# Two gathered tables fetched row by row in turn, with rings of 10 and 9 rows

**Trace summary.** How to read it: one execution, slowest core, us unless ns; L and a number is a source line. 1 busy time by engine, 2 the same in 40 slices (tenths; PEclk the granted TensorE clock), 3 DMA queues, 4 the chain that set the end, 5 groups by cost and what they waited for, 6 DMA issues and landing times.

```text
span 2574.1 us, 21748 instructions
## 1 busy us (share of the span) xinstructions
PE 2024.0 (79%) x6744; PEld 1080.5 (42%) x6744; DVE 1657.1 (64%) x4007; ACT 524.1 (20%) x1321; POOL 1619.6 (63%) x1543
## 2 busy tenths in 40 slices
PE   5998768877887677996687898789777776858676
PEld 2555434433333233674364465436334342423233
DVE  2234576787687756678868746585756694666743
ACT  2261211211121112302212221232121111212011
POOL 0000477777677777667776756476777777777773
PEclk8999879988988888898798899889989897988888
DMA  7883499999999999999999989899999999999996
GB/s 291 327 334 123 161 406 400 409 403 407 410 408 386 410 388 383 396 376 362 340 386 362 385 329 384 309 384 359 411 387 410 409 381 395 380 358 388 393 409 245
DMA packets 248097, 938.62 MB, mean 365 GB/s; under 512 B 31344, under 2 KB 35824, under 8 KB 232624
## 3 DMA queue, kind: packets, MB, share of 16 engines
q0 software_dynamic: 221184, 805.40, 80.5%
q1 hardware_dynamic: 19248, 125.32, 12.4%
q10 hardware_dynamic: 7552, 6.51, 0.8%
HBM read 934.49 MB, written 2.63 MB: 364 GB/s over the span
## 4 chain that ended last, share of the span: by engine, by line
POOL 32%; PE 28%; DMA 16%; issue 12%; DVE 10%; ACT 1%; ACTq 1%; DVEq 0%; SPq 0%; POOLq 0%
POOL big L469 24%; PE psum L1001 16%; DMA big<-in_peer_u,idx 14%; POOL big L477 8%; PE psum L822 4%; DVE big L1380 3%; PE psum L843 2%; PE psum L884 1%; PE psum L787 1%; DMA big<-in_peer_v,idx 1%; PE psum L924 1%; PE psum L1038 1%; ACTq L505 1%; ACT diag L702 1%; PE psum L809 0%
## 5 line engine op out<-in xcount | busy, mean ns | idle before, releaser
L1001 PE MATMUL psum<-big,diag 128*128 128x512 f32 x2816 | 1319.1, 627 | 409.4 <-ACT diag L702 402.7
L1380 DVE SCALAR_TENSOR_TENSOR big<-big 128x1024 f32<-128x1024 f32 x768 | 933.9, 1225 | 554.8 <-DMA big<-in_peer_u,idx 534.7
L469 POOL DMA_INDIRECT big<-in_peer_u,idx x768 | 825.2, 1075 | 562.7 <-DVE flag L1212 286.4
L1001 PEld LDWEIGHTS psum<-big,diag 128*128 128x128 f32 x2816 | 559.5, 202 | 1119.0 <-issue 1067.3
L477 POOL DMA_INDIRECT big<-in_peer_v,idx x768 | 790.4, 1029 | 361.6 <-issue 194.0
L702 ACT ACTIVATE diag<-ident,wts 128x128 f32<-128x128 f32 x704 | 245.5, 394 | 471.3 <-PE psum L1001 453.8
L843 PE MATMUL psum<-big 128*128 128x384 f32 (+2 forms) x768 | 181.1, 397 | 29.4 <-ACT big L561 13.5
L692 ACT ACTIVATE tanh<-inner 128x16 f32<-128x16 f32 x48 | 10.3, 215 | 867.4 <-DVE inner L1388 867.4
L843 PEld LDWEIGHTS psum<-big 128*128 128x128 f32 x768 | 133.2, 200 | 81.6 <-issue 32.4
L822 PE MATMUL psum<-big 128*128 128x384 f32 x384 | 131.0, 501 | 9.8 <-DVE big L1459 6.5
L884 PE MATMUL psum<-big 128*128 128x256 f32 (+1 forms) x768 | 131.1, 331 | 3.3 <-DMA big<-in_gla_w_in 1.5
(11 more groups left out here) (186 smaller groups left out, 1284.4 us busy)
## 6 DMA issues: line engine op xcount, KB each, us to landing
big<-in_ada_w SPq DMA_DIRECT2D x48, 1024.0 KB, 7.0
big<-in_peer_wq SPq DMA_DIRECT2D x24, 1024.0 KB, 8.1
big<-in_gla_w_in SPq DMA_DIRECT2D x24, 1024.0 KB, 8.3
big<-in_peer_u,idx POOLq DMA_INDIRECT x768, 6.6
big<-in_peer_v,idx POOLq DMA_INDIRECT x768, 6.8
big<-in_rg_w_in SPq DMA_DIRECT2D x8, 1024.0 KB, 10.6
big<-in_gla_w_out SPq DMA_DIRECT2D x8, 1024.0 KB, 8.2
big<-in_rg_w_out SPq DMA_DIRECT2D x4, 1024.0 KB, 6.5
```

The lines of the kernel that those rows point to most:

```text
L469: pool.indirect_dma_start(ubuf[n % US], None, u_rows, bass.IndirectOffsetOnAxis(ap=idx[kept(g)][:, j:j + 1], axis=0)).then_inc(u_in[n % US ...
L1001: mm = pe.matmul(acc[t][:, half * 512:(half + 1) * 512], diag[k % DS][:, :], vbuf[n % VS][:, half * 512:(half + 1) * 512], start=False, st ...
L1380: dve.scalar_tensor_tensor(ubuf[n % US], ubuf[n % US], 0.5, x, ALU.mult, ALU.mult, accum_out=dot[:, j:j + 1]).then_inc(u_free, 1)
```

**Starting point.**

| | before |
|---|---|
| time, median of 3 runs | 2574.0 us (2571.99 to 2584.11) |
| the profiled execution: time, span | 2575.95 us, 2574.1 us |
| busy: TensorE, VectorE, GpSimd, ScalarE | 2024.0, 1657.1, 1619.6, 524.1 us |
| mean granted TensorE clock | 0.891 |
| indirect fetches | 768 of each table, 805.40 MB of 938.62 MB in all |
| HBM read over the span | 364 GB/s |

**Computes.**

```
sc, pos = lax.top_k(cand, PEER_TOPK);  eid = take_along_axis(cid, pos);  gate = softmax(sc)
ub  = jnp.take(u_tab, eid, axis=0)                           # first table
act = jax.nn.gelu(jnp.einsum('td,thkd->thk', xb, ub))
vb  = jnp.take(v_tab, eid, axis=0)                           # second table
out = jnp.einsum('thk,thkd->td', gb * act, vb)
```

**Modification.** GpSimd first issues block 0's 16 first-table rows; from then on it issues a second-table row of block g and a first-table row of block g+1 in turn. The rings become 10 rows for the first table and 9 for the second. VectorE's sums are described by a list `SIDE` with the same rows as before, and the waits that only counted TensorE's rows now count VectorE's too. The lists `AT` have new slot numbers.

```diff
-US, VS, DS = 8, 11, 8
-VECTOR_ROWS = (0, 2, 4, 6, 8, 10, 12, 14)
-ON_VECTOR = [TOPK * g + j for g in range(16, 24) for j in VECTOR_ROWS]
+US, VS, DS = 10, 9, 8
+SIDE = ((16, 24, (0, 2, 4, 6, 8, 10, 12, 14)),)
+ON_VECTOR = [TOPK * g + j for first, end, js in SIDE for g in range(first, end) for j in js]
...
 AT = {
...
+            for j in range(TOPK):
+                first_table(0, j)
             for g in range(NBLK):
                 for j in range(TOPK):
-                    first_table(g, j)
-                for j in range(TOPK):
                     second_table(g, j)
+                    if g + 1 < NBLK:
+                        first_table(g + 1, j)
...
                     last = g - 4 if g < 16 or g >= 28 else 12 + g % 4
                     dve.wait_ge(v_free, on_tensor((last + 1) * TOPK))
+                    if on_vector((last + 1) * TOPK):
+                        dve.wait_ge(side_done, on_vector((last + 1) * TOPK))
...
                 if g >= 3:
                     dve.wait_ge(sem("diag_ready"), on_tensor((g - 2) * TOPK))
+                    if on_vector((g - 2) * TOPK):
+                        dve.wait_ge(side_done, on_vector((g - 2) * TOPK))
```

More of the change, by code:

```diff
@@ L75, with sum_of, on_vector @@
 NBLK = len(BLOCKS)
+SUMS = []
+for _first, _end, _js in SIDE:
+    for _k, _t in enumerate(sorted({BLOCKS[_g][2] for _g in range(_first, _end)})):
+        SUMS.append((_first, _end, _t, _k))
+def sum_of(g):
+    return next(k for k, (first, end, t, part) in enumerate(SUMS) if first <= g < end and t == BLOCKS[g][2])
+FIRST_ROWS = {min(m for m in ON_VECTOR if sum_of(m // TOPK) == k): k for k in range(len(SUMS))}
 def on_tensor(n):
     return n - sum(m < n for m in ON_VECTOR)
+def on_vector(n):
+    return sum(m < n for m in ON_VECTOR)
 class Stream:
@@ L141 @@
     "PE": (
-        "QQQQQQQQQQQQSSSSSSSSSSSSSSSSSSSSSSSSSSSSSSSSSSSSSSSSSSSSSSSSSSSSSSSSSSSSSSSSSSSSSQQQQPQPQQQPPPPPQQPP"
-        "PPPPPQQPPPPPPPPPPPPPPPPPPPPPPPPPPPQPQPPPPQQQQQQQQQQQQSSSSQSQQQQQPPP",
[8 rows of a table removed]
-    "ACT": (
-        "SQQQQQQQQQQQQSSSSSSSSSSSSSSSSSSSSSSSSSSSSSSSSSSSSSSSSSSSPQQQQPQQPQPPPPPQPQPPPQPPQPPPPPPPPPPQQPPPPPPQ"
-        "QQQQQQQQQQQSSSQSSQSQQQQQPPPP",
[6 rows of a table removed]
+        "QQQQQQQQQQQQSSSSSSSSSSSSSSSSSSSSSSSSSSSSSSSSSSSSSSSSSSSSSSSSSSSSSSSSSSSSSSSSSSSSSQQQQQQQQPPPPPPPQQPP"
+        "PPPPPQQPPPPPPPPPPPPPPPPPPPPPPPPPPPQQPPPPPQQQQQQQQQQQQSSSSQQSQQQQPPP",
[8 rows of a table added]
+    "ACT": (
+        "SQQQQQQQQQQQQSSSSSSSSSSSSSSSSSSSSSSSSSSSSSSSSSSSSSSSSSSSPQQQQQQQPPPPPPPQPQPPPQPPQPPPPPPPPPPQQPPPPPPQ"
+        "QQQQQQQQQQQSQQSSSSSQQQQQPPPP",
[6 rows of a table added]
          864]),
     "DVE": (
-        "STTTTTTTTSSVVSVSVVVSVVSVVVVVVVVSSSVSSVVVVVVVSVVVVVVSSSSSVSSVSSSSVVSSVSSVVVSSSVSSSVSSVVVSSSVSSSVVVVSS"
-        "SVVSVVSVVVSVPVVTVVVVVVTPPPPPPPPPPPPPPPPPPPPPPPPPPPPPPPPPPTTSSSSSPPP",
[8 rows of a table removed]
+        "STTTTTTTTVVSVSSVSVSVVVSVVVVVVVSVSVVSVSVSVVVVVVSVVVVSVVSVVVSVSSSVSSVSVSSSVSSSVVVVSSSVSSSVSVVSSSSSVVSV"
+        "SVVSVVSVSVSSSPTTVVVVVVVPPPPPPPPPPPPPPPPPPPPPPPPPPPPPPPPPPTTSSSSSPPP",
[8 rows of a table added]
 }
@@ L268, in build @@
         vbuf = [part((US + i) * D, D) for i in range(VS)]
-        side = part(19 * D, D)
+        side = [part((19 - i) * D, D) for i in range(1)]
         glab = slab[4:6]
@@ L586, in mixer @@
                     g_end = {(1, 0): 16, (0, 0): 24, (1, 1): 40, (0, 1): 48}[w, i]
-                    if (w, i) == (0, 0):
-                        act.wait_ge(sem("side_added"), 1)
                     act.wait_ge(v_free, on_tensor(g_end * TOPK))
+                    added = sum(end <= g_end for first, end, t, part in SUMS)
+                    if added:
+                        act.wait_ge(sem("side_added"), added)
                     for k, b in enumerate(acc_banks[w]):
@@ L1004, in rows_of @@
                         mm.then_inc(v_free, 1)
[L1005 to L1011, removed]
+                    if j == TOPK - 1:
+                        for first, end, tile, part in SUMS:
+                            if g == end - 1:
+                                pe.wait_ge(side_done, on_vector(end * TOPK))
+                                for half in range(2):
+                                    mm = pe.matmul(acc[tile][:, half * 512:(half + 1) * 512], ident[:, :],
+                                                   side[part][:, half * 512:(half + 1) * 512], start=False, stop=True,
+                                                   skip_group_check=True)
+                                mm.then_inc(sem("side_added"), 1)
                     stages(n + 1)
@@ L1192, in choose @@
                     dve.wait_ge(sem("w_ready"), 24)
-                    dve.wait_ge(side_done, len(ON_VECTOR))
+                    dve.wait_ge(side_done, on_vector(24 * TOPK))
                 elif t and g >= 4:
@@ L1347, in second_row @@
                 g, j, k = n // TOPK, n % TOPK, ROW_AT[n]
+                total = side[SUMS[sum_of(g)][3]]
                 dve.wait_ge(v_in[n % VS], 16 * (n // VS + 1))
                 dve.wait_ge(sem("w_ready"), g + 1)
-                if k == 0:
-                    dve.tensor_scalar(side, vbuf[n % VS], wts[g % 3][:, j:j + 1], None, ALU.mult).then_inc(side_done, 1)
+                if n in FIRST_ROWS:
+                    used = [m + 1 for m in range(FIRST_ROWS[n]) if SUMS[m][3] == SUMS[FIRST_ROWS[n]][3]]
+                    if used:
+                        dve.wait_ge(sem("side_added"), used[-1])
+                    dve.tensor_scalar(total, vbuf[n % VS], wts[g % 3][:, j:j + 1], None, ALU.mult).then_inc(side_done, 1)
                 else:
                     dve.wait_ge(side_done, k)
-                    dve.scalar_tensor_tensor(side, vbuf[n % VS], wts[g % 3][:, j:j + 1], side, ALU.mult, ALU.add
+                    dve.scalar_tensor_tensor(total, vbuf[n % VS], wts[g % 3][:, j:j + 1], total, ALU.mult, ALU.add
                                              ).then_inc(side_done, 1)
```

**Outcome.** The edit cost 1.2% of the run time.

The changed kernel takes 2604.96 us (median of 10 runs, 2599.72 to 2633.67), the kernel before in the same comparison 2575.92 us (2569.98 to 2594.93): a ratio of 1.0119, 95% interval 1.0084 to 1.0155. It is 29 us slower; the forecast was 2540 us.

A forecast was written before the change was run, and what follows sets the result against it. The prediction took the DMA queues to bound the kernel once the fetches run. Regaining half of 77 us lost in dry stretches gave 2574 - 38 = 2536 us; it predicted 2540 us, range 2495 to 2588 us.

The forecast's parts named there:

- the pitch taken as a constant: GpSimd's issue from 500 to 750 us: 186 rows in 250 us, 1.34 us a row, used for the new order too.
- the stretch taken as full and safe: 500 to 750 us: the DMA queues are full there, share 1.02, 407 GB/s.
- That most ring waits would go: GpSimd's waits, 150.9 us for TensorE and 49.2 us for VectorE: nine or ten rows in turn cover 24 or 27 us.
- the stretches named as dry: 1150:1300, 1450:1600, 1600:1800 and 2200:2400, at 353 to 374 GB/s, lose 18, 16, 26 and 16 us against 407 GB/s.
- the 77 us that the dry stretches had lost: Four stretches between 1150 and 2400 us lose 77 us against 407 GB/s; half, 38 us, was taken as regained.
- The index wait: Sample's first to second layer: cover falls from 256 to 225 fetches, so GpSimd may wait 42 us for indices.
- the 2596 us given for this case: Whole kernel's time if the mixer's chain can't shrink: 42 us of index wait, only 20 us regained elsewhere.

**Why the prediction was wrong.**

**The main cause.** The forecast was 2540 us, faster; the kernel took 2605 us, 1.2% slower. The change made VectorE's dot products run in gapless bursts, and such bursts double the time that GpSimd needs to issue a fetch, 1.99 us for 0.94 us. With a wait that puts a gap after each dot and nothing else changed, the changed kernel took 2531 us, 1.8% faster than the kernel before; with dots of one tensor input instead of two (the product with the tokens left out) it took 2508 us. The issues of the changed kernel took 102 us more than before in total, which takes back most of the 114 us by which GpSimd's waits for ring rows fell; a new wait of 54 us for indices came on top. The hold-up turned a gain of 1.8% into a loss of 1.2%.

**Why the new order does it.** Before, a block's first-table rows came together, one about every 1.3 us, and a dot takes 1.15 us: VectorE waited a little ahead of most dots, and GpSimd got through. It chose the next indices while second-table rows were fetched, when no dots were due. In turn, a first-table row comes every 2.7 us without a stop. While VectorE chooses indices, rows pile up, and afterwards it works them off without a gap: in the trace of the changed kernel ten dots from 846 to 858 us, five issues of 1.9 to 2.0 us beside them, one per two dots. A row then comes every 2.29 us, where the queues could move one in about 1.3 us, and they run dry. Of the 768 dots 239 started less than 1.2 us after the one ahead, before 96; with the gap one did.

**The step that failed** was the pitch taken as a constant: the forecast read 1.34 us a row from a full stretch, said that no transfer and no arithmetic was added, and counted GpSimd's waits alone. But 0.94 us of issue and 0.30 us ahead of it leave 1.24 us a row at best, hardly under the queues' 1.3 us, so a slower issue shows at once. In 500 to 750 us, the stretch taken as full and safe, the rate fell from 407 to 387 GB/s; fetch 512 started 43 us late, before any wait of the mixer. With the gap after each dot that part was as fast as before (690.8 us from the first fetch to fetch 512, before 692.3, changed 736.1). The sign of it stood in the trace before: issues of 1.99 us beside gapless dots, three in a row from 1006 to 1013 us, of which one:

```profile
1007.42 1.22 DVE L1380 SCALAR_TENSOR_TENSOR big<-big 128x1024 f32<-128x1024 f32 x1
1008.57 0.09 DVE L1380 DVE_READ_ACCUMULATOR big<-big 128x1 f32 x1
1008.57 1.22 DVE L1380 SCALAR_TENSOR_TENSOR big<-big 128x1024 f32<-128x1024 f32 x1
1008.62 1.99 POOL L477 DMA_INDIRECT big<-in_peer_v,idx  x1 [0.30 <-issue]
```

The Trainium skill states the rule, in "SBUF — State Buffer", section "Who interferes with whom": a VectorE instruction with two SBUF inputs contends with a GpSimd instruction that reads SBUF, because its second input comes through a read interface that they share. The traces agree for this case's indirect fetches, whose indices lie in SBUF: 1.99 us beside two-input dots, 0.94 us beside one-input ones of the same length. That it is the reading of the indices that collides, no run here shows by itself.

**That most ring waits would go** was right in kind: the waits for ring rows fell from 217 to 103 us, and the stretches named as dry came up to 389 to 401 GB/s. The forecast took half of the 77 us that the dry stretches had lost, 38 us, as regained. With the gap after each dot in both kernels the change is worth 39 us (2570.24 us before, 2530.98 us after). So without the hold-up that term is about right; but the half was a choice and not worked out, so that it comes so close is partly luck.

**The index wait**, named as the strongest way to a slower kernel and sized at 42 us (the new order leaves 226 fetches between the two points, not 225, which makes it 40), came: 53.9 us at block 24. But it isn't what made most of the difference, and that the 2596 us given for this case lie near the measured time is luck. From fetch 512 to fetch 768 (fetches of both tables counted), the stretch with this wait, the kernel before took 418.5 us and the changed one 430.8 us: 12 us more, not 54, since there the waits for ring rows fell from 41 to 10 us. With the old order put back at that boundary alone the wait for indices vanished, a wait of 47 us for TensorE came in its place, and the kernel took 2593 us, 12 us less; its first fetch came 12 us late for a reason that stays open, so the boundary may be worth up to about 35 us. With the gap after each dot the wait is still there, 61 us, that stretch takes 430.9 us, and the kernel is faster than before all the same. What the mixer's chain would allow if it were shorter was not tried.

**What to carry to other kernels.**

When GpSimd issues the fetches that set the pace, the mean length of an issue belongs in the sum, beside its waits; compare it with its shortest, and look at what VectorE does during the long ones. Spreading work evenly over time can make the consumer run in bursts: after each pause it works off a backlog, and a burst can cost more than the waits that were removed. Where two-input VectorE operations must run beside such fetches, a semaphore wait between them, which cost VectorE about 0.1 us each here, gave back 74 us.

**What was not expected of the hardware.**

- A gap of 0.03 us after the accumulator's read lets most issues through: dots every 1.26 us with it left the issue at 0.96 us, dots every 1.15 us without it made it 1.99 us. Over the whole trace 60 of 890 issues beside the spaced dots still took over 1.5 us.
- One-input operations of the same length, equally gapless, hold nothing up: none of 835 issues beside them took over 0.95 us.
- TensorE's mean granted clock rose from 0.89 to 0.98 between 500 and 1000 us, that is from a mean with a part at the lower level of 1.2 GHz to nearly all at 2.4 GHz, with no more busy time (385.5 us before, 381.4 us after). In that stretch TensorE waited before 111.2 us in 11 waits for a block's diagonals, up to 16.3 us at once, and after 94.5 us in 119 waits for single rows, at most 4.4 us. GpSimd's waits for TensorE there were small either way, 22.6 us before and 20.4 us after, so the faster clock had little to give.
